# A two-layer hybrid block: first weight slab and input loaded in smaller pieces, PSUM banks of the branch products rotated over three, and three engine schedules reordered

**Trace summary.** The page is one execution under the profiler, slowest core; times in us unless marked ns, Lnnn a source line. Parts: engine busy times, 40 slices in busy tenths (PEclk is TensorE's granted clock), DMA queues, the critical chain, the costliest instruction groups (busy, mean ns, idle before and its releaser), DMA issues.

```text
span 984.6 us, 21231 instructions
## 1 busy us (share of the span) xinstructions
PE 969.4 (98%) x7852; PEld 860.9 (87%) x7852; DVE 776.6 (79%) x1242; ACT 631.4 (64%) x992; POOL 12.2 (1%) x33
## 2 busy tenths in 40 slices
PE   9999999999999999999999999999999999999997
PEld 8998987777789999999999989877777999998886
DVE  5799835986788998878778996459777789887886
ACT  6964525776656666767679444276856566666666
POOL 0000001000000000000000000010000000000000
PEclk9999999999999999999999999999999999999999
DMA  7562335354545565555534533344445446565554
GB/s 268 170 206 96 114 105 182 128 173 129 192 150 183 183 207 185 187 192 183 189 109 167 193 107 111 123 165 151 151 141 180 160 162 202 183 215 191 193 188 159
DMA packets 46100, 164.27 MB, mean 167 GB/s; under 512 B 5856, under 2 KB 6032, under 8 KB 46016
## 3 DMA queue, kind: packets, MB, share of 16 engines
q1 hardware_dynamic: 44352, 159.85, 48.7%
q10 hardware_dynamic: 864, 1.89, 0.6%
q0 software_dynamic: 800, 1.33, 0.4%
HBM read 161.48 MB, written 1.05 MB: 165 GB/s over the span
## 4 chain that ended last, share of the span: by engine, by line
PE 77%; ACT 11%; DVE 6%; issue 5%; DMA 1%; ACTq 0%; DVEq 0%; SPq 0%
PE psum L495 75%; ACT sb_rw L1038 5%; ACT sb_hi L1038 3%; DVE sb_lo L1461 1%; DMA sb_raw<-w_stream 1%; DVE sb_rw L1535 1%; ACT sb_inv L1038 1%; PE psum L872 1%; DVE sb_rw L1483 1%; ACT L1038 1%; DVE sb_qb L1508 0%; PE psum L693 0%; ACT sb_hh L1038 0%; PE psum L566 0%; DVE sb_rw L1630 0%
## 5 line engine op out<-in xcount | busy, mean ns | idle before, releaser
L1461 DVE TENSOR_TENSOR sb_lo<-sb_raw,sb_hi 128x1024 fp32r<-128x1024 f32 x296 | 356.4, 1220 | 52.5 <-ACT sb_hi L1038 48.4
L1038 ACT ACTIVATE sb_hi<-sb_raw 128x1024 fp32r<-128x1024 f32 (+1 forms) x298 | 309.4, 1051 | 106.2 <-PE psum L495 87.3
L495 PE MATMUL psum<-sb_hh,sb_hi 128*128 128x256 f32 x800 | 202.2, 288 | 1.2 <-DVE sb_hl L1468 1.2
L495 PE MATMUL psum<-sb_o,sb_hi 128*128 128x256 f32 (+1 forms) x992 | 198.6, 326 | 0.3
L495 PE MATMUL psum<-sb_hl,sb_hi 128*128 128x256 f32 x800 | 198.3, 283 | 0.0
L495 PEld LDWEIGHTS psum<-sb_o,sb_hi 128*128 128x128 f32 x992 | 159.2, 191 | 14.1 <-issue 1.1
L495 PEld LDWEIGHTS psum<-sb_hh,sb_hi 128*128 128x128 f32 x800 | 153.1, 191 | 8.0 <-issue 2.9
L495 PEld LDWEIGHTS psum<-sb_hl,sb_hi 128*128 128x128 f32 x800 | 153.6, 192 | 0.3
L495 PE MATMUL psum<-sb_o,sb_lo 128*128 128x256 f32 x688 | 128.3, 283 | 0.0
L495 PE MATMUL psum<-sb_hh,sb_lo 128*128 128x256 f32 x800 | 119.1, 283 | 0.0
L495 PEld LDWEIGHTS psum<-sb_o,sb_lo 128*128 128x128 f32 x688 | 105.7, 191 | 3.7
(11 more groups left out here) (193 smaller groups left out, 1087.8 us busy)
## 6 DMA issues: line engine op xcount, KB each, us to landing
sb_raw<-w_stream SPq DMA_DIRECT2D x300, 512.0 KB, 4.0
sb_pm<-mix_par ACTq DMA_DIRECT2D x2, 512.5 KB, 3.5
y_t<-sb_rw SPq DMA_DIRECT2D x3, 256.0 KB, 2.1
sb_pm<-mix_par SPq DMA_DIRECT2D x1, 512.5 KB, 9.8
sb_x<-x_t ACTq DMA_DIRECT2D x1, 512.0 KB, 5.7
sb_x<-x_t SPq DMA_DIRECT2D x1, 512.0 KB, 6.2
sb_rw<-final_g POOLq DMA_DIRECT2D x1, 512.0 KB, 3.6
sb_cf<-const_f SPq DMA_DIRECT2D x1, 454.0 KB, 8.3
```

Of the source, the lines that this page charges most:

```text
L495: return pe.matmul(out, lhsT, rhs, start=start, stop=stop, skip_group_check=True)
L1038: return act.activation(out, in_, func, scale=scale, bias=bias, **kw)
L1461: tt(lo[:, s, :], raw[:, s, :], hi[:, s, :].bitcast(F32), ALU.subtract).then_inc(lo_done, 1)
```

**Starting point.**

| what | us |
|---|---|
| time, median of 3 runs | 986.24 (986.17 to 986.38) |
| the profiled execution, its time / its span | 986.38 / 984.6 |
| TensorE busy | 969.4 (98%) |
| VectorE busy | 776.6 (79%) |
| ScalarE busy | 631.4 (64%) |
| mean HBM rate over the span | 165 GB/s |

**Reference program.**

```python
def reference(x, ...):                       # x (1, 256, 1024), DEPTH = 2
    for l in range(DEPTH):
        h = rms_norm(x, norm_mix_g[l])
        proj = h @ w_in[l]                   # 1024 -> 7936 columns
        pa, pb, pc, pg = jnp.split(proj, GROUP_POINTS, axis=-1)
        oa = rwkv7_time_mix(pa, ...)         # 8 heads of 64, recurrence over tokens
        ob = stick_breaking_attention(pb)    # 8 heads of 64
        oc = differential_attention(pc, ...) # 4 heads, two softmax maps each
        ga, gb, gc = jnp.split(jax.nn.sigmoid(pg), N_BRANCHES, axis=-1)
        merged = ga * (oa @ w_branch_a[l]) + gb * (ob @ w_branch_b[l]) + gc * (oc @ w_branch_c[l])
        x = x + merged @ w_out[l]
        x = x + conv_ffn(rms_norm(x, norm_ffn_g[l]), ffn_w_up[l], ffn_conv_w[l],
                         ffn_conv_b[l], ffn_w_down[l])   # 1024 -> 5632 -> 1024
    return rms_norm(x, norm_final_g)
```

**Patch.** Five things. (1) The first slab is loaded in two halves of its columns, each with its semaphore, and `x` in three parts of 2, 2 and 4 tiles instead of two of 4; the first two go out on ScalarE's queue. (2) In the first slab TensorE makes the three products of a tile together instead of all hi ones ahead of all lo ones, and VectorE makes the low half of the weights ahead of the low part of `x`. (3) Five matmuls of zeros run at the start instead of eight. (4) The outputs of D66 to D73 rotate over banks 0, 1 and 2 as all those ahead of them do, instead of through 5, 6, 1, 2, 7, 5, 0, 1. (5) All three lists are rewritten: work pieces stand between other slabs.

```diff
--- before.py
+++ after.py
@@ -87,16 +87,14 @@
         OUTS.append("dve")
 
 
-BANK = [0, 1, 2, 5] + [(m - 4) % 3 for m in range(4, len(OUTS) - KT - 8)]
-_r = (len(BANK) - 4) % 3
-BANK += [5, 6, _r, (_r + 1) % 3, 7, 5, (_r + 2) % 3, _r] + [5, 3, 6, 7] * 2
+BANK = [0, 1, 2, 5] + [(m - 4) % 3 for m in range(4, len(OUTS) - KT)] + [5, 3, 6, 7] * 2
 BEFORE = {m: max(p for p in range(m) if BANK[p] == BANK[m]) for m in range(len(OUTS)) if BANK[m] in BANK[:m]}
 EMPTIED = {m: OUTS[:m + 1].count(OUTS[m]) for m in range(len(OUTS))}
 HALVES = {}
 for _n, _s in enumerate(DENSE):
     if _s[0] in BY_TOKEN and _s[-1] % BY_TOKEN[_s[0]] == BY_TOKEN[_s[0]] - 1:
         HALVES[_n - 1] = HALVES[_n] = len(HALVES) // 2
-TURN_BANK = ((4, 6), (7, (_r + 1) % 3))
+TURN_BANK = ((4, 6), (7, 3 - BANK[len(OUTS) - KT - 1] - BANK[len(OUTS) - KT - 2]))
 
 
 
@@ -130,26 +128,25 @@
 
 
 STEPS = placed(
-    "D0-1 + D2 +2 D3-4 +2 D5 +2 D6-9 +2 D10-15 + D16-18 +3 D19 +4 D20-21 + D22 +3 D23 +7 D24 + D25-27 +2 D28 +7 "
-    "D29 +2 D30 +2 D31 + D32 + D33 + D34 + D35 + D36 + D37 + D38 + D39 + D40-41 + D42 +3 D43-45 + D46-47 +3 D48 "
-    "+2 D49 +2 D50 +2 D51-52 +2 D53 +4 D54-56 +4 D57 + D58 +3 D59 + D60 +4 D61-62 + D63 + D64 +2 D65-72 +3 D73-74 "
-    "+ D75-81")
+    "+ D0-2 +3 D3-4 + D5 + D6-9 +2 D10-12 +3 D13-18 +3 D19 +3 D20-21 + D22 +2 D23 +4 D24 +3 D25-27 +11 D28 +2 D29 "
+    "+ D30 + D31 + D32 + D33 + D34 + D35 + D36 + D37 + D38 + D39 + D40-41 + D42 +3 D43-45 +2 D46 +2 D47-48 + D49 "
+    "+5 D50-51 +2 D52-53 +5 D54-56 +3 D57 + D58 +3 D59 + D60 +4 D61-62 + D63 + D64 + D65-68 + D69-72 +3 D73-75 + "
+    "D76-81")
 
 ACT_STEPS = placed(
-    "+ D0 + E0 D1 + E1-2 + D2-4 E3 + E4 D5-6 E5-6 + E7 + D7-10 E8 + E9 + E10 D11 +2 E11 D12-14 E12 D15 E13-14 "
-    "D16-17 + E15-16 D18 + E17 D19 + E18 + D20 + E19-20 + D21-22 +3 D23 +2 D24 +3 E21 E24-26 +2 D25 +4 E27-28 "
-    "D26-27 +2 E29 +2 D28 + D29 E30 +5 D30-31 +2 E31 + D32 +2 D33-34 +2 E32 D35-36 E33 E36 + D37 E37 D38-39 + "
-    "D40-41 + E40 + D42-43 +3 D44 E41 E44 D45 + D46-47 +3 E45 +2 D48 E48 D49-50 +3 D51 E49 D52-53 +4 E52 + D54 + "
-    "E53 D55 +3 D56 + D57 E56 +2 E57 D58 +2 D59 +3 D60 +4 D61-62 E62 D63 + D64-65 E63 + D66-67 + D68-72 +2 D73 + "
-    "D74-75 E74-75 D76-77 E76 D78-79 E77 D80 E78-79 D81 + E80-81")
+    "+ D0 + E0 D1 E1 D2 +2 D3 E2-3 D4 + E4 D5 E5 D6 + D7 + E6-7 D8-10 E8 + E9 + E10 D11-12 + D13 + E11-12 D14-15 "
+    "E13 D16 E14-15 + D17 + E16 D18 E17-18 D19-20 +2 D21 +3 D22 +6 D23-24 E19 + E20-21 E24-28 D25 E29-30 +3 E31 "
+    "+4 D26 +2 D27 +5 D28 E32 D29 +3 E33 D30-31 + D32 + D33-35 +2 D36 E36 D37-38 + E37 +2 D39 +2 D40-41 E40 + "
+    "D42-43 +3 E41 E44 + D44-47 E45 +2 D48 +2 D49 E48 +4 D50-51 +2 E49 D52 +2 D53 E52-53 +2 D54 + D55-56 +3 E56 "
+    "+2 D57 + E57 + D58 +2 D59 +4 D60 + D61-62 E62-63 + D63-65 + D66 + D67 + D68-72 + D73 + D74 E74-75 D75-76 E76 "
+    "D77-79 E77-79 D80-81 + E80-81")
 
 DVE_STEPS = placed(
-    "+ D0 E0-1 D1 E2-3 +2 D2 +2 E4 D3-4 E5 +2 D5 E6-7 + D6 E8 D7-8 E9 D9 E10 D10 + E11-12 + D11-13 E13 D14 + E14 "
-    "D15 + E15-16 D16-17 E17 D18 E18 + D19 E19 +3 E20 +4 D20 +2 D21 + E21 D22 +3 D23 + D24 + D25 + E25 +3 D26 +4 "
-    "E26 D27 E27-28 +2 D28 + D29 +4 E29 D30-31 E30-31 D32 + E32 +3 D33-36 E33 +3 D37-39 + D40 + D41-43 +4 D44-45 "
-    "+2 D46 +2 D47-49 +4 D50 +3 D51-52 + D53 +4 E37 + D54-55 +2 D56-57 +3 E58 +2 D58-59 +3 E59 D60 + D61 + D62-65 "
-    "+2 E64 D66-68 + E65-68 D69-70 E69-71 D71-72 +2 E72-73 D73 + E74 D74-75 E75-77 D76-79 E78-79 D80 E80 D81 E81 "
-    "+")
+    "+ D0 E0-1 D1 +2 E2-3 D2-4 E4 + E5 +2 D5 E6 + E7 D6 E8 D7-8 + E9 D9-10 E10 +2 E11 D11-12 E12-13 D13-14 + E14 "
+    "D15-16 E15-16 + E17 D17-18 E18 + E19 D19-20 +3 E20 + D21 +3 D22 + E21 +5 E25 D23 + D24 +10 D25 + E26-28 D26 "
+    "+ D27 +2 D28-29 + E29-32 D30-31 +4 D32-36 +2 E33 +2 D37-39 + D40 + D41-43 +4 D44-46 +4 D47-48 +4 D49 + D50 "
+    "+3 D51-53 E37 +3 D54-56 +4 D57 +3 E58 +3 D58-59 +3 D60 E59 +2 D61-65 E64 + D66 E65-66 D67-68 E67-68 D69 E69 "
+    "D70 E70-71 D71-72 +3 E72-73 D73 + D74 E74-75 D75 E76 D76-78 E77-79 D79-80 E80 D81 E81 +")
 TIMES = {}
 ORD = {}
 for _s in STEPS:
@@ -176,7 +173,7 @@
     _o += _w
 NPM = _o + _o % 2
 UPS = PM["wa_up"][0]
-X_PART = [slice(0, 4), slice(4, 8)]
+X_PART = [slice(0, 2), slice(2, 4), slice(4, 8)]
 HALF = [slice(0, SLAB // 2), slice(SLAB // 2, SLAB)]
 NPF = 8 + 8 * FT
 
@@ -337,7 +334,8 @@
         slab_done, half_done = sem("slab_done"), sem("first_tokens_done")
         emptied = {"act": sem("emptied_act"), "dve": sem("emptied_dve")}
         const_in, fin_loaded = sem("const_in"), sem("fin_loaded")
-        x_in = [sem(f"x_in{b}") for b in range(2)]
+        x_in = [sem(f"x_in{b}") for b in range(3)]
+        first_in = sem("first_half_in")
         first_hi, first_lo = sem("first_half_hi"), sem("first_half_lo")
         down_done = sem("down_done")
         zeros_set, zeros_used = sem("zeros_set"), sem("zeros_used")
@@ -438,9 +436,10 @@
         @block.sync
         def _(sp):
 
-            sp.dma_start(raw[:, 0], w_in[0]).then_inc(raw_in[0], 16)
+            sp.dma_start(raw[:, 0, HALF[0]], w_in[0, :, HALF[0]]).then_inc(first_in, 16)
             sp.dma_start(pm[:, 0:UPS], mix_in[0, :, 0:UPS]).then_inc(mix_in_s, 16)
-            sp.dma_start(x[:, X_PART[1], :], x_t[:, X_PART[1], :]).then_inc(x_in[1], 16)
+            sp.dma_start(raw[:, 0, HALF[1]], w_in[0, :, HALF[1]]).then_inc(raw_in[0], 16)
+            sp.dma_start(x[:, X_PART[2], :], x_t[:, X_PART[2], :]).then_inc(x_in[2], 16)
             for s in (1, 2):
                 sp.dma_start(raw[:, s], w_in[s]).then_inc(raw_in[s], 16)
             sp.dma_start(cf[:, :], cf_in).then_inc(const_in, 16)
@@ -590,16 +589,14 @@
 
             def first_slab():
 
-                pe.wait_ge(first_hi, 1)
+                pe.wait_ge(first_lo, 1)
                 for k in range(KT):
                     if k == KT // 2:
-                        pe.wait_ge(hi_done, 1)
+                        pe.wait_ge(lo_done, 1)
                     pe.wait_ge(split_l, k + 1)
-                    hi_mm(bank[0][:, 0:T], hi[:, 0, k * P:(k + 1) * P], (hh[:, k, :], hl[:, k, :]), k == 0)
-                for k in range(KT):
-                    if k % (KT // 2) == 0:
-                        pe.wait_ge(lo_done if k else first_lo, 1)
-                    last = mm(bank[0][:, 0:T], lo[:, 0, k * P:(k + 1) * P], hh[:, k, :], False, k == KT - 1)
+                    cols = slice(k * P, (k + 1) * P)
+                    last = split_mm(bank[0][:, 0:T], (hi[:, 0, cols], lo[:, 0, cols]), (hh[:, k, :], hl[:, k, :]),
+                                    k == 0, k == KT - 1)
                 last.then_inc(slab_done, 1)
 
             def head_sums(b0, src):
@@ -1002,8 +999,8 @@
 
 
             pe.wait_ge(zeros_set, 1)
-            for n in range(8):
-                last = mm(bank[7][:, 0:T], XSQ[:, 0, 0:P], XSQ[:, 0, :], n == 0, n == 7)
+            for n in range(5):
+                last = mm(bank[7][:, 0:T], XSQ[:, 0, 0:P], XSQ[:, 0, :], n == 0, n == 4)
             last.then_inc(zeros_used, 1)
             for l in range(DEPTH):
                 pe.wait_ge(mix_in_s, 16 * l + 16)
@@ -1117,8 +1114,8 @@
                             else:
                                 if b < 2:
                                     first_hi_of(b)
-                                if b % 2 == 0:
-                                    act.wait_ge(x_in[b // 2], 16)
+                                if b < 3:
+                                    act.wait_ge(x_in[b], 16)
                             for t in (2 * b, 2 * b + 1):
                                 do(hh[:, t, :], x[:, t, :], ACT.Copy, scale=par("g", t)).then_inc(split_h, 1)
                             if l and b:
@@ -1355,12 +1352,13 @@
 
             def first_hi_of(half):
 
-                act.wait_ge(raw_in[0], 16)
+                act.wait_ge(raw_in[0] if half else first_in, 16)
                 do(hi[:, 0, HALF[half]], raw[:, 0, HALF[half]], ACT.Copy).then_inc(hi_done if half else first_hi, 1)
                 if half == 0:
                     act.wait_ge(mix_in_s, 16)
 
-            act.dma_start(x[:, X_PART[0], :], x_t[:, X_PART[0], :]).then_inc(x_in[0], 16)
+            for b in range(2):
+                act.dma_start(x[:, X_PART[b], :], x_t[:, X_PART[b], :]).then_inc(x_in[b], 16)
             act.preload_act_table_set("natural_log_exp_and_others")
             for l in range(DEPTH):
                 own.base, own.n = l * ACT_OWN["layer"], 0
@@ -1557,9 +1555,9 @@
                         lo_x(l, 1, KT - 1)
                     elif l == 0:
                         for half in range(2):
+                            first_lo_of(half)
                             for t in range(2, KT) if half else range(2):
                                 lo_x(l, 0, t)
-                            first_lo_of(half)
                         for n in range(1, AHEAD):
                             split(n, n, None, None)
                     else:
```

**Estimate beforehand.** TensorE was taken to bound the kernel, busy 969.4 of 984.6 us. The sum was 986.2 - 1.9 (head) + 1.4 (rotation) - 1.2 (new lists) = 984.5 us, range 981.5 to 988.0.

**Outcome.** New time over old: 1.0086, so slower.

The changed kernel took 994.76 us (median of 4 runs, 993.92 to 996.08) beside 986.31 us for the kernel before on the same chip: ratio 1.0086, interval 1.0068 to 1.0103. It is slower by 8.4 us.

The account below looks back on a forecast made before the run.

Parts of the forecast that it names:

- The head gains 1.9 us.: Start of kernel: half the bytes let ScalarE's first split start 1.5 us earlier; turned product order adds 0.4 us.
- The 0.4 us that I counted for the turned order of products: End of TensorE's first slab: no longer ending with eight low products behind the weights' low half gains some 0.4 us.
- The rotation costs 0.7 us a layer.: Branch products: four pairs stall 0.3 to 0.4 us each, 1.4 us a layer; losing a 0.67 us wait nets 0.7.
- the strongest way to the other side: Branch products: VectorE in a 1.2 us split as each bank fills, four stalls about 1 us each, 989 us; slower: chance 0.22.
- The new lists gain 0.6 us a layer.: Mixing stage: TensorE idles some 3.2 us a layer; new order, not priced by row, allowed 0.6 us each, 1.2 in all.

**Why the prediction was wrong.**

I forecast 984.5 us, range 981.5 to 988.0, mostly through gains at the head and from the new lists; the kernel took 994.76 us, 8.4 us more than before. All three terms missed, and two had the wrong sign.

**The main cause** is the new order of work together with the banks: the three new lists alone make the kernel before slower by 5.05 us (990.93 beside 985.88), and the rotation over three banks adds 2.2 us in each layer on top of them in the traces; putting the old banks back in the changed kernel brought the ratio to the kernel before from 1.0086 down to 1.0054. By the traces the parts are 3.8 us for the lists, 4.4 us for the banks and 0.7 to 0.9 us for the head, 8.9 to 9.1 where the profile shows 8.35; the times of one kernel scatter by 1 to 2.4 us, once by 3.6, so the parts are not known better than that.

**"The head gains 1.9 us."** The wrong sign: it lost 0.74 us by the end of the second slab. The start was read rightly, 4.71 us against my 4.7. The step that failed is that I passed over the five zero matmuls in place of eight, a change that I put at nothing without a reason. All ten of their records are 0.43 us apart, where the last of eight zeros come 0.21 us apart, so they end with TensorE still at 1.2 GHz; the first slab and a quarter of the second then ran with matmuls 0.21 us apart instead of 0.12, until 13.8 us. The same edit alone in the kernel before showed a granted clock of 0.50 from 10 to 13 us and cost 1.3 us (987.27 beside 985.97; the interval allows 0.1 to 2.0). In the changed kernel with the old banks, again with five zeros, the clock was at 0.50 from 9.0 to 15.8 us. So all three profiles with five zeros have such a stretch, each at another place, and none of the five with eight zeros has one. With eight zeros back in the changed kernel the pace was 0.12 us at once, and the second slab ended 1.00 us earlier. "TensorE: Matmul & The Clock Gate", Part 1, of the Trainium skill says that a gate in front of the array passes half of the clock's pulses after idling and all of them once the engine has been busy, 1.2 and 2.4 GHz; the paces of 0.21 and 0.12 us for 256 columns agree for the lower level and come near for the upper one. When the level falls is less plain in these traces: in two of the three profiles with five zeros it fell only while TensorE was working on the first slab, at about 9.0 and 9.8 us. The second miss in this term: with x in three parts the third is issued last of the head's loads. ScalarE waited 0.63 us for it in one profile and 1.49 and 1.30 us in two others with the same loads, where it had not waited before. So even with the clock right the second slab ended only 0.26 us earlier than in the kernel before. Nor does a gain there reach the end whole, as I took for granted: of the 1.00 us from the eight zeros 0.6 was left. The 0.4 us that I counted for the turned order of products, and the new loads, were not measured alone.

**"The rotation costs 0.7 us a layer."** The right mechanism, mis-sized: at the four pairs of branch products, where I had 1.4 us a layer, TensorE waits 2.98 us in the first layer and 3.54 in the second, and the net cost is 2.2 us. In the first layer three waits were 0.49 to 0.53 us, a little over my 0.3 to 0.4. The fourth was 1.47 us, since VectorE's list has a split ahead of the emptying, and that split waited 2.04 us for ScalarE. As the strongest way to the other side I had named VectorE busy with a split while each bank fills, at about 1 us a stall and 989 us in all (by my own terms 989.7), but held it for the less likely case; the four stalls average 0.75 and 0.89 us. I had also not asked how much worse the rotation would be without the new lists: alone in the kernel before it cost 27.5 us (1013.41 beside 985.88). Part of what the new VectorE list does is to empty D64's output ahead of the third branch's norm, which the rotation needs. It is a condition of the rotation and no gain of its own.

**"The new lists gain 0.6 us a layer."** The wrong sign, and a term without a row under it: TensorE's idle time of 3.2 us a layer bounds what a reorder can win, and says nothing of what it can lose. The lists cost 1.7 to 2.4 us a layer by the last slab ahead of the four pairs (D65), over the profiles that have them. One place is shown: two splits (2.35 us) ahead of the masking on VectorE make TensorE stand 0.94 us. Moving one of them took that wait away and made a wait of 0.4 us for ScalarE, at 109 us, one of 1.0 us; the time fell by 1.0 us (989.93 beside 990.93), no more than the scatter. Which of the three lists holds that second wait, and where the rest of their cost sits, is open: no run changed one list alone. In the old lists a slab (D28) stands between the pieces of other work behind D27 and in the new ones eleven pieces come ahead of it, which would fit, but it was not tried.

**What to carry to other kernels.**

When a diff replaces a hand-placed order of work, give it a range to both sides; a small share of idle time caps the gain alone. When buffers are cut down to a short rotation, write down for each reuse the producer's last use, the consumer's place in its own list and what stands ahead of it there; whether the rotation cost 2 us or 13 us a layer hung on the lists, and the longest waits in the traces were for VectorE's place in its own. Work that seems to do nothing, such as zero matmuls at the start, may be what keeps the clock up, and when loads make the real work start earlier it has to be timed anew.

**What the runs showed of the hardware.**

Two long idle stretches of TensorE cost more than their own length. In the kernel before with only the rotation added, waits of 5.43 and 4.41 us were each followed by matmuls at a granted clock of 0.67 and 0.56 over the next 4 to 6 us, and groups of eight took 3.39 and 3.75 us instead of 1.99. Waits of 0.5 to 1.5 us at the branch products of the changed kernel were not: eight matmuls took 2.06 to 2.08 us behind each of them.

At the head the level also fell back once it had risen. In the kernel before with five zeros, TensorE was idle for 2.24 us, started the first slab at 8.07 us with matmuls 0.12 us apart at a granted clock of 1.00, and was at 0.50 from 10 to 13 us although it was busy there. In the changed kernel with the old banks it started the first slab at 6.70 us with matmuls 0.12 us apart, stood 0.76 us for VectorE, and was at 0.50 from 9.0 to 15.8 us, busy for 5.97 of these 6.8 us. The same two heads with eight zeros were at 1.00 from 7 to 16 us.

The table by windows prints a granted clock of 1.00 for 5 to 10 us of the changed kernel, while its matmuls start 0.21 us apart. At the very start of a run the distance between matmuls is the surer sign.
